# Recurrence of a hybrid decoder layer: vector masks and the diagonal inverse in another order

**Trace summary.** One profiled execution on the slowest core, in us unless ns is written; L12 is line 12 of the kernel. 1 busy time (PEld: TensorE's weight loads), 2 busy tenths in 40 slices (PEclk: granted clock), 3 DMA queues, 4 the chain that ended last, 5 costly groups with the idle time before them and its releaser, 6 DMA issues. The chain is left out here.

```text
span 3971.2 us, 78617 instructions
## 1 busy us (share of the span) xinstructions
PE 3568.5 (90%) x26303; PEld 2160.9 (54%) x26303; DVE 2460.0 (62%) x4152; ACT 1797.2 (45%) x2997; POOL 1502.7 (38%) x1508
## 2 busy tenths in 40 slices
PE   6699999999999982999999489989989989997999
PEld 4344444444444432888888355555555555554444
DVE  6434153241433426766874299999999999994554
ACT  2323232232322323545552256766766666773333
POOL 1001011010100103556664257767767767771222
PEclk7799999999999995868885599999999999998999
DMA  7111211112111122212210110111101101014555
GB/s 287 56 54 67 65 51 63 55 65 64 51 62 54 68 90 50 52 42 50 60 46 24 53 51 10 51 26 33 54 11 49 44 17 51 22 36 166 190 186 179
DMA packets 212461, 268.58 MB, mean 68 GB/s; under 512 B 118650, under 2 KB 164386, under 8 KB 205634
## 3 DMA queue, kind: packets, MB, share of 16 engines
q1 hardware_dynamic: 210329, 262.89, 20.7%
q0 software_dynamic: 704, 0.68, 0.1%
q10 hardware_dynamic: 1040, 0.00, 0.0%
HBM read 166.61 MB, written 96.89 MB: 66 GB/s over the span
## 5 line engine op out<-in xcount | busy, mean ns | idle before, releaser
L1882 POOL TENSOR_TENSOR plo<-p 128x512 f16<-128x512 f32 (+2 forms) x864 | 911.4, 1071 | 426.6 <-ACT p L1904 415.3
L1904 ACT ACTIVATE p<-psc,xb,sc 128x512 f32<-128x512 f32 (+3 forms) x1152 | 855.3, 743 | 440.3 <-PE psc L1995 428.6
L2047 DVE TENSOR_REDUCE mx<-pm 128x1 f32<-128x512 f32 (+3 forms) x1200 | 732.5, 636 | 75.1 <-PE pm L1926 62.3
L1974 PE MATMUL po<-v,p 128*128 128x129 f16 x4224 | 522.5, 221 | 45.6 <-ACT oev L1896 36.4
L1976 PE MATMUL po<-v,plo 128*128 128x65 f16 x4224 | 491.0, 193 | 0.0
L1974 PEld LDWEIGHTS po<-v,p 128*128 128x128 bf16 x4224 | 391.7, 98 | 150.2 <-POOL plo L1882 42.4
L623 POOL CAST stage<-qn 128x512 f16<-128x512 f32 x64 | 39.1, 610 | 1132.3 <-DVE qn L560 1132.3
L1926 PE MATMUL pm<-ka,qa 128*128 128x512 f16 (+3 forms) x1200 | 442.5, 372 | 20.0 <-DVE mx L2047 17.3
L1976 PEld LDWEIGHTS po<-v,plo 128*128 128x128 f16 x4224 | 381.5, 98 | 99.6 <-issue 1.1
L1993 PE MATMUL psc<-qa,ka 128*128 128x512 f16 (+3 forms) x1152 | 421.2, 366 | 0.0
L1995 PE MATMUL psc<-qb,kb 128*128 128x512 f16 (+3 forms) x1152 | 420.1, 365 | 0.0
(11 more groups left out here) (336 smaller groups left out, 6250.1 us busy)
## 6 DMA issues: line engine op xcount, KB each, us to landing
xt<-in_x SPq DMA_DIRECT2D x36, 512.0 KB
scratch_z<-stage SPq DMA_DIRECT2D x72, 256.0 KB, 2.0
y<-scratch_y SPq DMA_DIRECT2D x35, 512.0 KB
g<-scratch_g SPq DMA_DIRECT2D x35, 512.0 KB
xr<-in_x SPq DMA_DIRECT2D x34, 512.0 KB, 5.9
scratch_qk<-stage SPq DMA_DIRECT2D x64, 256.0 KB, 2.6
scratch_g<-stage SPq DMA_DIRECT2D x64, 256.0 KB, 2.0
out<-o SPq DMA_DIRECT2D x32, 512.0 KB, 3.0
```

The costliest lines, as they stand in the source:

```text
L1882: nc.gpsimd.tensor_tensor(plo[:, k % NP, 0:w], p32[:, k % NP, 0:w], hi[:, 0:w], ALU.subtract)\
L1904: nc.scalar.activation(p32[:, k % NP, 0:w], psc[k % 2][:, 0:w], ACT.Exp, bias=xb[:, u, b, x // 4:x // 4 + 1], scale=m.sc[:, 0:1]).then_inc ...
L1974: nc.tensor.matmul(o[:, oc:oc + VW], hi[:, c0:c0 + P], v[:, u, x, 0:VW], start=(x == 0 and t % 2 == 0), stop=False, skip_group_check=True)
L2047: nc.vector.tensor_reduce(mx[:, s, t, q:q + 1], pm[g][:, 0, 0:w], AX.X, ALU.max).then_inc(pm_d.sem, 1)
```

**Starting point.**

| what | before |
|---|---|
| median of 3 runs | 3966.53 us (3956.55 to 3986.04) |
| the profiled execution's own time | 3973.13 us |
| its span | 3971.2 us |
| TensorE busy (matmul) | 3568.5 us, 90% |
| VectorE busy | 2460.0 us, 62% |
| ScalarE busy | 1797.2 us, 45% |
| GpSimd busy | 1502.7 us, 38% |
| mean granted TensorE clock | 0.919 of full speed |
| 16 pairs of `start_inverse` transposes (recurrence) | first at 1573.1 us, last at 2158.2 us |

**Reference program.**

```python
def rwkv7_time_mix(z, mu, w0, w2, a0, a2, k_k, k_a, r_k, ln_g, ln_b):
    ...
    log_w = -DECAY_SCALE * jax.nn.sigmoid(w0 + jnp.tanh(wd) @ w2)
    a = jax.nn.sigmoid(a0 + ad @ a2)
    kk = kk / jnp.maximum(jnp.linalg.norm(kk, axis=-1, keepdims=True), 1e-12)
    k = k * (1.0 + (a - 1.0) * k_a)
    ...
    def step(state, inp):
        r_t, w_t, k_t, v_t, kk_t, a_t = inp
        sa = jnp.einsum('bhij,bhj->bhi', state, -kk_t)
        state = (state * w_t[:, :, None, :]
                 + sa[..., :, None] * (kk_t * a_t)[:, :, None, :]
                 + v_t[..., :, None] * k_t[:, :, None, :])
        return state, jnp.einsum('bhij,bhj->bhi', state, r_t)
    _, o = lax.scan(step, state0, xs)
    ...
```

**Patch.** Three places of the recurrence's lists are set in another order; no operation is added or taken away. On TensorE the gate logits of block n+3 go ahead of the first product of the inverse of block n+1. On VectorE `start_inverse` of a block goes from the end of a step to the next step, behind the two b-score masks. The fifth row of the forward substitution goes ahead of `widened` of level 1, and the second chunk's mask of the k scores goes behind rows 6 and 7 and the corner.

```diff
@@ TensorE
                     if there(n):
                         solve(n, 0)
+                    if there(n + 3):
+                        logits(n + 3)
                     if there(n + 1):
                         below(n + 1, 0, 0)
-                    if there(n + 3):
-                        logits(n + 3)
                     if there(n):
                         state(n, 0)
@@ VectorE
                     if there(n + 2):
                         masked(n + 2, 0, abr[:, (n + 2) % 3], b_mm, b_d)
                         masked(n + 2, 1, abr[:, (n + 2) % 3], b_mm, b_d)
+                    if there(n + 1):
+                        start_inverse(n + 1)
                     if there(n - 1):
                         mean(n - 1)
...
                     if there(n + 2):
-                        forward_rows(n + 2, 1, 4)
+                        forward_rows(n + 2, 1, 5)
                     if there(n + 1):
                         widened(n + 1, 1, 0)
                         widened(n + 1, 1, 1)
+                    if there(n + 2):
+                        forward_rows(n + 2, 6, 7)
+                        forward_corner(n + 2)
+                    if there(n + 1):
                         masked(n + 1, 1, akr[:, (n + 1) % 2], k_mm, k_d)
-                    if there(n + 2):
-                        forward_rows(n + 2, 5, 7)
-                        forward_corner(n + 2)
                     if there(n + 3):
                         kk_unit(n + 3)
...
                     if there(n + 3):
                         operands(n + 3)
-                    if there(n + 2):
-                        start_inverse(n + 2)
```

**Estimate beforehand.** A loop through VectorE, TensorE and the diagonal blocks' DMA was taken to set the step; 4.5 us gross less 2.3 us for late output, about 2 us per step, 26 us over some 13 steps, gave 3941 us (3892 to 3990).

**After the run.** New time over old: 1.0184, so slower.

| what | before | after |
|---|---|---|
| median | 3976.28 us (4 runs) | 4051.36 us (4 runs) |
| ratio | | 1.0184, 95% interval 1.0111 to 1.0257 |
| the profiled execution's own time, its span | 3973.13, 3971.2 us | 4048.95, 4047.0 us |
| granted clock, 1650 to 2150 us | 0.78 | 0.73 |

A forecast was written before the change was run, and what follows sets the result against it.

The forecast's parts named there:

- Putting the b masks into VectorE's wait for the DMA takes 2.5 us off its path: VectorE, recurrence step: b masks of 2.52 us go into its idle time before the transposes, 2.5 us off the path.
- The mask behind the corner makes output about 2.3 us late: TensorE, second chunk's output: reads the later k mask, so output, token transposes and next b scores start about 2.3 us late.
- 4.5 us gross less 2.3 us, 2 us net per step: Recurrence step: gross gain less the late output, about 2 us per step; 26 us over some 13 full steps.
- The strongest way to the other side: a new wait lets the clock fall, 3993 us: TensorE, wait ahead of output: clock falls, net loss 2 us per step, about 3993 us; 0.18 for slower by over 1%.
- The rival's sum: TensorE after the new wait: output, transposes and b scores take some 4 us longer, net loss 2 us per step.

**Why the prediction was wrong.**

3941 us were forecast (3892 to 3990) and 4051.4 us measured. The main cause: in the new order TensorE waits 1.96 us in every step for the level-1 transposes of VectorE, its granted clock falls from 1.00 to 0.50 there, and it stays at 0.50 for some 23 us, through the output and the token transposes into the next b scores. A step of the recurrence takes 44.4 us instead of 39.3 us in the mean. It is shown by a pair of kernels: with the second chunk's k mask put back to its old place the kernel took 4020.3 us (ratio to before 1.0143), with the wait and the half clock still in nearly every step; with that and four useless products put into the wait, 2 us more work per step, it took 3929.6 us (ratio 0.989), and the clock rose from 0.75 to 0.95.

- *Putting the b masks into VectorE's wait for the DMA takes 2.5 us off its path.* The move did what it was to do: that wait, 67.2 us in sum before, is 5.3 us after. But VectorE then waited 12.65 us per step for the b scores, which a half-clocked TensorE brought late. With both new waits of TensorE away the kernel was 1.1% faster than before (ratio 0.989, 0.9836 to 0.9943), a step of 35.7 us. So a gain was there to be had; how much of it is this move's, and how much comes from the useless products that filled the one wait, was not measured.
- *The mask behind the corner makes output about 2.3 us late.* Right as a mechanism, and undersized: output waited 3.30 us for the mask in every second step once useless products filled the wait at the third level. In the changed kernel itself it did not show, because half-clocked products reach the output later than the mask does.
- *4.5 us gross less 2.3 us, 2 us net per step.* This is the step that failed. The sum took TensorE's durations as fixed and moved only starts. In this stage they are not: the kernel before, the changed one and six partial versions have between 30.8 and 32.5 us of step times granted clock (less the 2 us of useless products where they stand), though the step goes from 35.7 to 44.7 us. So nearly all of the difference between these orders is in the clock, and the sum had no term for it.
- *The strongest way to the other side: a new wait lets the clock fall, 3993 us.* The mechanism was named as a rival (0.18 for slower by over 1%), but at the wrong place and with too low a price. The wait that counted came at the third level, not ahead of the second output. The prediction did not look there: it gave no price to the fifth row of the forward substitution, set ahead of the widening, which is 0.7 us of the 1.96 us. The other 1.2 us come behind four rows that took 3.1 us beside GpSimd's pooling and 1.6 us in a step without it; they stand with the fifth row put back too, and a step then still took 44.4 us. The rival's sum counted 4 us lost on output, transposes and b scores; from the third level to the start of the next b scores TensorE took 21.7 us (1805.19 to 1826.85), and 11.7 us (1854.39 to 1866.11) with both waits away, so 10 us were lost.

No single move carries the loss. Putting back the fifth row alone gave 4045.1 us (ratio to before 1.0199), the k mask alone 4020.3 us (1.0143), both 4025.6 us (1.0105, 1.0046 to 1.0163); so the start of the inverse and the logits, all that is then left of the change, cost 1.0% by themselves. These orders have small waits at different places, and the clock falls at some of them. The wait alone does not decide it: with both put back it fell for 61 us behind a wait of 0.92 us at the second level, and with both waits away a wait of 0.97 us at the same products left it at 1.00.

The Trainium skill, page "TensorE: Matmul & The Clock Gate", section "HAM oscillation — how this bites in real kernels", describes a loop whose wait in every turn sends TensorE back to the half clock in every turn. The trace agrees in kind: 1.00 ahead of the wait, 0.50 behind it, in each step. The waits of that loop, for a DMA, are given as some 3 to 5 us; here 1.96 us were enough.

Open: why a wait of about 1 us brings the fall at one time and not at another; why the half clock holds for some 24 us here although TensorE is busy, for 61 us with the row and the mask put back, and for 11 us (0.53 from 1852 to 1863 us) behind a wait of 2.33 us in a step of the kernel before; and why three orders with different waits (1.96 us; 1.96 us with the mask early; 1.23 and 1.03 us) all come to 44.4 us per step. The last has a near reason: in all three the clock falls at the third level or the output right behind it and is back some 3 us into the next b scores, so a step has about 24 us at half clock and 20.5 us at full. Why it comes back there is not shown.

**What to carry to other kernels.**

Where TensorE is near full but its granted clock is below 1, price an order by the waits that it makes on TensorE, and not by the starts of the other engines alone: with a wait of 1.2 to 2 us in every step a step took 44.4 us here, against 39.3 us where only some had one. Look at the instruction just ahead of the fall; to test whether it is the clock, fill that wait with products that nothing reads, and expect the next late operand to show. Measure it, too: waits of about 1 us brought the fall in some steps and not in others. A reorder that shortens another engine's path can still lose, if it leaves or makes small waits on TensorE.

**What the hardware did that was not expected.**

- TensorE stood in the profile as busy 22.89 of 23 us with 136 products at a clock of 0.50, and 22.44 of 23 us with 223 products at 1.00: its busy share tells neither from the other.
- 2 us of useless products per step made a kernel 91 us faster (4020.3 to 3929.6 us; by the ratios to the kernel before, 1.0143 to 0.989, 2.5%).
- VectorE's products of 64x2 elements took 0.59 us while GpSimd worked and 0.13 us while it stood idle. The Trainium skill, page "SBUF — State Buffer", section "SBUF: two separate sides", says that a VectorE operation with two inputs in SBUF and a GpSimd operation that reads SBUF exclude each other at a shared port. These two durations agree with it, and so does the reduction behind the product, with one input, which took 0.15 us in both; no run isolated it.
